# Adaptive-norm weights loaded in another order, and the shift's product added behind the convolution of the recurrence branch

## The chip, the cores and the metric

The kernel runs on one core of a Trainium2 chip. The metric is device time in microseconds (us) of one execution. TensorE (PE) multiplies matrices and transposes, VectorE (DVE) and ScalarE (ACT) work on rows, GpSimd (POOL) scales attention rows, and SyncE (SP) issues the loads of weights. Everything is float32.

## What is computed

Two transformer blocks run one after the other on 256 rows of width 1024; the first has two layers, the second two more with a mixture of experts. Only the entry of the first layer is touched. There the rows are normalised, scaled and shifted by values made from the condition `c`, and projected:

```python
def adaln(c, w_mod, b_mod):
    mod = jax.nn.silu(c) @ w_mod + b_mod
    return jnp.split(mod, 6, axis=-1)

def modulate(x, g, shift, scale):
    return rmsnorm(x, g) * (1.0 + scale[:, None, :]) + shift[:, None, :]

sh_m, sc_m, g_m, sh_f, sc_f, g_f = adaln(c, mod_w, mod_b)
h = modulate(x, norm_mix, sh_m, sc_m)
(a_gate, a_x, q, kc, vc, ks, vs, kw, vw, gts) = _split(h @ w_in, IN0_SIZES)
y_a = rg_lru(causal_conv(a_x, conv_w, conv_b), wa, ba, wx, bx, lam) * jax.nn.gelu(a_gate)
```

`causal_conv` is a convolution of width 4 along the rows, with zeros in front of the first row. `a_x` is 512 wide, and its weights are the columns 512 to 1023 of `w_in`.

## The kernel before

The rows are kept turned, as `xT`, `xn` and `hT`: eight chunks of 128 features by 256 rows. Weights come in pieces of up to 2 MB through a ring of six slots. The order of the pieces is written out in `weight_pieces`: SP goes through it, waits where a slot still holds an older piece (`slots_released`), and issues the load. PE calls `use(key)` to wait for a piece and `release()` when it is done with it; the release is sent with the next matmul that carries no other signal. The i-th in0 piece (`("in0", i)`) holds 512 columns of `w_in`: in0_1 is the recurrence branch, in0_3 the compressed keys and values and more, in0_2 the queries, in0_0 the gate, in0_4 the rest. Layer 0's adaLN matrix is 12 pieces of 512 columns: 0 and 1 are the shift, 2 and 3 the scale.

An adaLN piece goes through four engines. PE multiplies it by the condition (`ada_start`, eight matmuls of 32 columns by 512, into a bank of its own from 4 up). ScalarE copies the rows (`ada_pieces`, L1982). PE transposes them in four steps into bank 3 (`ada_columns`), for which VectorE must have read the piece before. VectorE sums them into `mods` and adds the bias (L2539, L2545).

The start runs so. PE turns the input rows. ScalarE squares them, PE sums the squares, ScalarE and VectorE make the root and its inverse, and VectorE scales the rows (L2497, into `xn`). Beside that the four adaLN pieces go their way. VectorE then makes the scale column (`scale_cols`, L2553) and ScalarE makes the modulated rows chunk by chunk (`norm_shift`, L1965): `hT = xn * ac + mod`. PE turns the third group of small vectors (L1111 on), and multiplies in0_1 by `hT` in four tiles of 128 features, eight chunks each (`to_T`). VectorE copies each tile out (L2705) and convolves it at once (L2707, L2710). Then PE does in0_3: two tiles of two groups for the compression, whose results VectorE adds to position terms block by block (L2740), then a key and a value tile interleaved with the compression matmuls. After these come the recurrence's own matmuls, from the convolved `xc`, then in0_2, in0_0 and in0_4. Between the convolutions and the block additions VectorE has a chain of twelve small operations for the recurrence's lambda (L2716 to L2731), for which ScalarE provides an exponential and a logarithm (L2069 to L2071).

Of the kernel before, what the change touches and what calls it, by code (L numbers as in the profile page):

```python
# [22 lines left out]
ACT = mybir.ActivationFunctionType  # L23
# [3 lines left out]
P = 128  # L27
D = 1024
DC = D // P
T = 256  # L30
# [58 lines left out]
def ada(matrix, first=0, end=12):  # L89
    return [("ada", matrix, s) for s in range(first, end)]  # L90
# [5 lines left out]
    "start": ada(0, 0, 4),  # L96
# [47 lines left out]
def weight_pieces():  # L144
    out = list(ADA_AT["start"])
    out += [("in0", 1), ("in0", 3), ("lru",), ("cmp",), ("in0", 2), ("in0", 0), ("in0", 4)] + ADA_AT["lru"]
    out += [("out", 0, 0), ("out", 0, 1)]
    out += ffn_pieces(0) + ADA_AT["norm1"]
    out += [("in1", s) for s in (2, 3, 0, 1)] + [("out", 1, 0), ("out", 1, 1)]
    out += ffn_pieces(1)  # L150
    for layer in range(2):
        for _ in ("ctx", "x") if layer == 0 else ("both",):
            out += [("in2", layer, s) for s in (1, 2, 0)]
            out += [("mla", layer), ("tab",), ("out2", layer, 0), ("out2", layer, 1)]
        for g in range(NG):
            out += [("moe", layer, kind, g, s) for kind in range(3) for s in range(4)]
    return out


def program(nc, A):  # L160
    ctx = ExitStack()
    with ctx:
# [180 lines left out]


# [51 lines left out]
        ada_total = len(ADA_AT["start"] + ADA_AT["lru"] + ADA_AT["norm1"]) \  # L396
# [283 lines left out]
        def _(pe):  # L680
# [29 lines left out]
            def from_dve():  # L710

                n["from_dve"] += 1
                pe.wait_ge(dve_made_for_pe, n["from_dve"])
# [40 lines left out]
            def release():  # L754
                owed.append(1)
# [315 lines left out]
            def ada_start(key):  # L1071

                w = use(key).rearrange("p (c n) -> p c n", c=DC)
                b = banks[4 + n["ada"]]
                for c in range(DC):
                    j = c % 4
                    mm(b[32 * j:32 * j + 32, :], csil[:, c, :], w[:, c, :], start=(c < 4), stop=(c >= 4),
                       signal=ada_rows if c == DC - 1 else None)
                release()
                if n["ada"] > n["turned"]:  # L1080
                    ada_columns()
                    n["turned"] += 1
                n["ada"] += 1
                ada_log.append(key[1:])
# [11 lines left out]
            ada_start(ADA_AT["start"][0])  # L1096
# [5 lines left out]
            for key in ADA_AT["start"][1:3]:  # L1102
                ada_start(key)
            for key in ADA_AT["start"][3:]:
                ada_columns()
                n["turned"] += 1
                ada_start(key)
            ada_columns()
            n["turned"] += 1
# [3 lines left out]
            for i in range(2):  # L1113
                turn(b[:, 384 + i * 32:416 + i * 32], pe_rows[:, i * P:(i + 1) * P],
                     pe_to_dve if i == 1 else None)


            w = use(("in0", 1)).rearrange("p (c n) -> p c n", c=DC)
            for m in range(LC):
                b = bank_for_dve()  # L1120
                to_T(b[:, 0:T], w, m * P, P, signal=pe_to_dve)
            release()
            w = use(("in0", 3)).rearrange("p (c n) -> p c n", c=DC)
            for m in range(2):
                b = bank_for_dve()
                for g in range(2):
                    o = m * P + g * HD
                    to_T_halves(b[:, g * T:(g + 1) * T], (w, w), (o, o), pe_to_dve if g else None)

# [12 lines left out]
            pe.wait_ge(dve_made_for_pe, n["from_dve"] + LC + 1)  # L1142
# [4 lines left out]
            pe.wait_ge(dve_made_for_pe, n["from_dve"] + LC + 2)  # L1147
# [6 lines left out]
            release()  # L1154
            for m in range(LC):
                b = bank_for_act()
                from_dve()
# [744 lines left out]
        def _(act):  # L1902
# [71 lines left out]
            def ada_pieces(count):  # L1974
                for _ in range(count):
# [5 lines left out]
                    rows = banks[4 + k] if k < len(ADA_AT["start"]) else banks[2]  # L1981
# [81 lines left out]
            ada_pieces(len(ADA_AT["start"]))  # L2063
# [3 lines left out]
            norm_shift(hT, xn, lambda c: mod(0, 0, c), lambda c: ac(0, c))  # L2067
            from_dve()
            link(nc.scalar.activation(lam[:, 0:4], vec("l0_lru_lambda", 0, 4), ACT.Abs))  # L2069
# [385 lines left out]
        def _(dve):  # L2455
# [239 lines left out]
            ada_pieces(ADA_AT["start"])  # L2695
            link(scale_cols(0, 0, 1, gain="l0_norm_mix"))
            dve.drain().then_inc(dve_made_for_act, 1)
            b = job()
# [3 lines left out]
            link(nc.vector.memset(axp[:, :, 0:3], 0.0))  # L2702
            for m in range(LC):
                b = job()
                nc.vector.tensor_copy(axp[:, m, 3:], b[:, 0:T]).then_inc(dve_read, 1)  # L2705
                dve.wait_ge(dve_read, n["dve"])
                link(ts_(xc[:, m, :], axp[:, m, 0:T], vec("l0_conv_w", m), vec("l0_conv_b", m),  # L2707
                         ALU.mult, ALU.add))
                for k in range(1, 4):
                    ins = stt(xc[:, m, :], axp[:, m, k:k + T], vec("l0_conv_w", 4 * k + m), xc[:, m, :],  # L2710
                              ALU.mult, ALU.add)
                    if k < 3:
                        link(ins)
                ins.then_inc(dve_made_for_pe, 1)
# [576 lines left out]
```

## Time and profile before

| | us |
|---|---|
| median of 3 runs | 1678.06 |
| lowest and highest run | 1672.56 and 1679.4 |
| span of the profiled execution | 1675.7 |
| PE busy in it | 1557.6 |
| VectorE busy | 695.0 |
| ScalarE busy | 347.3 |

The span runs from the first to the last instruction of one execution that the profiler recorded; the page gives no other time for that execution. Times within it are microseconds from its start. "PEld" is PE's loading of the stationary operand, which overlaps with its matmuls, "PEclk" the share of PE's full clock that was granted, and "SPq" SP's queue of instructions. An arrow `<-` names what ended a wait.

### The profile page before, as it was taken

Reading aid. Unit: us, or ns where it says so; the run is one execution under the profiler, and the core shown is the slowest. Engines: PE = TensorE matmul, PEld = TensorE weight load, DVE = VectorE, ACT = ScalarE, POOL = GpSimd, SP = SyncE. Lnnn points to the kernel's source line nnn. Section 1 sums busy time; section 2 is a strip of 40 time slices with the busy share of each in tenths; the row PEclk is TensorE's granted clock in tenths of the full one; section 3 lists DMA queues with packets and bytes.
Section 4 is the critical chain, followed back from the end, with each engine's and each line's share of the span. In section 5 each row is a group of like instructions: output and inputs, shape, how many; then the busy total and the mean of one; then the engine's idle time right before and its main releaser. Section 6 shows DMA issues by size and latency. Waiting matters only on the chain.

```text
span 1675.7 us, 22597 instructions
## 1 busy us (share of the span) xinstructions
PE 1557.6 (93%) x9541; PEld 1123.0 (67%) x9541; DVE 695.0 (41%) x1635; ACT 347.3 (21%) x811; POOL 96.6 (6%) x113
## 2 busy tenths in 40 slices
PE   6998999999999999999999999999999999996656
PEld 3785788888776788888887878744544776842212
DVE  2334377777416378877433134402212334310011
ACT  3144310000114330010124243310010334211100
POOL 0003200000002310000011102000000002000000
PEclk8999999999999999999999999899999999998988
DMA  9568579996583268669363244499999444789997
GB/s 354 175 232 284 207 278 352 344 341 244 195 241 124 86 219 310 233 247 335 127 226 111 73 151 178 175 403 409 409 409 397 174 151 168 283 349 409 409 409 306
DMA packets 167705, 441.02 MB, mean 263 GB/s; under 512 B 7690, under 2 KB 19636, under 8 KB 167604
## 3 DMA queue, kind: packets, MB, share of 16 engines
q1 hardware_dynamic: 166800, 439.12, 70.4%
q8 instruction: 76, 1.25, 0.3%
q10 hardware_dynamic: 804, 0.45, 0.1%
q14 instruction: 25, 0.20, 0.0%
HBM read 438.51 MB, written 1.05 MB: 262 GB/s over the span
## 4 chain that ended last, share of the span: by engine, by line
PE 77%; DMA 11%; issue 3%; ACT 3%; POOL 2%; PEld 1%; DVE 1%; SPq 1%; ACTq 0%; PEldq 0%; DVEq 0%
PE bank L688 74%; DMA ring<-in_w_down 4%; DMA scr<-in_w_gate 3%; DMA ring<-in_w_up 3%; PE bank L699 2%; POOL scr L2424 2%; PEld bank L688 1%; DMA ring<-in_l_mod_w 1%; SPq L621 1%; PE bank L744 1%; ACT scr L2027 0%; ACTq L2189 0%; ACT hT L1965 0%; ACT brow L1982 0%; DVE scr L2491 0%
## 5 line engine op out<-in xcount | busy, mean ns | idle before, releaser
L688 PE MATMUL bank<-hT,ring 128*128 128x256 f32 (+1 forms) x2416 | 477.8, 383 | 4.9 <-ACT hT L1965 3.8
L688 PEld LDWEIGHTS bank<-hT,ring 128*128 128x128 f32 (+1 forms) x2416 | 384.3, 177 | 83.5 <-issue 11.9
L688 PE MATMUL bank<-scr,ring 128*128 128x256 f32 (+3 forms) x1764 | 378.4, 377 | 2.0 <-DVE mods L2590 1.1
L688 PEld LDWEIGHTS bank<-scr,ring 128*128 128x128 f32 (+2 forms) x1764 | 311.9, 186 | 54.9 <-issue 9.8
L2572 DVE SCALAR_TENSOR_TENSOR scr<-scr,csil 128x512 f32<-128x512 f32 x420 | 293.6, 752 | 3.2
L688 PE MATMUL bank<-scr 128*32 128x512 f32 (+8 forms) x1504 | 202.6, 427 | 15.7 <-ACT scr L2392 3.8
L688 PE MATMUL bank<-ring,scr 128*32 128x512 f32 (+2 forms) x1408 | 179.7, 588 | 19.9 <-DMA ring<-in_w_down 13.6
L688 PEld LDWEIGHTS bank<-scr 128*32 128x32 f32 (+4 forms) x1504 | 123.8, 153 | 89.3 <-issue 74.0
L688 PEld LDWEIGHTS bank<-ring,scr 128*32 128x32 f32 (+2 forms) x1408 | 68.2, 118 | 121.0 <-issue 87.7
L2424 POOL TENSOR_SCALAR scr<-scr,small 128x256 f32<-128x256 f32 (+2 forms) x88 | 79.8, 926 | 1009.5 <-DVE small L2627 855.1
L1993 ACT ACTIVATE scr<-bank 128x256 f32<-128x256 f32 x44 | 16.9, 384 | 376.8 <-PE bank L688 376.8
L688 PE MATMUL bank<-scr,ctxT 128*32 128x512 f32 (+1 forms) x336 | 55.6, 663 | 27.9 <-DMA scr<-in_w_up 17.8
L3180 DVE TENSOR_TENSOR brow<-brow,bank 128x512 f32<-128x512 f32 x12 | 7.9, 685 | 144.5 <-ACT brow L2387 144.5
L2600 DVE TENSOR_TENSOR scr<-scr,bank 128x256 f32<-128x256 f32 x44 | 18.4, 418 | 118.0 <-ACT scr L1993 117.9
L688 PEld LDWEIGHTS bank<-scr,ctxT 128*32 128x32 f32 (+1 forms) x336 | 20.3, 136 | 61.4 <-issue 26.7
L699 PE MATMUL bank<-tab,scr 128*128 128x128 f32 (+1 forms) x261 | 42.6, 295 | 13.3 <-DMA scr<-in_x 6.7
L2513 DVE SCALAR_TENSOR_TENSOR xT<-bank,mods,xT 128x256 f32<-128x256 f32 x48 | 22.8, 483 | 71.3 <-PE bank L688 71.3
L688 PEld LDWEIGHTS bank<-ring,hT 128*128 128x128 f32 x288 | 46.1, 191 | 7.4 <-issue 3.1
L688 PE MATMUL bank<-ring,hT 128*128 128x256 f32 (+3 forms) x288 | 51.0, 317 | 0.0
L2377 ACT COPY scr<-bank 128x256 f32<-128x256 f32 x12 | 4.1, 375 | 221.6 <-PE bank L699 221.6
L2027 ACT ACTIVATE scr<-bank,small 128x256 f32<-128x256 f32 (+2 forms) x88 | 43.2, 498 | 30.5 <-DVE small L2639 22.7
L699 PEld LDWEIGHTS bank<-tab,scr 128*128 128x128 f32 (+1 forms) x261 | 30.7, 149 | 27.4 <-issue 13.0
(307 smaller groups left out, 1085.6 us busy)
## 6 DMA issues: line engine op xcount, KB each, us to landing
ring<-in_w_down SPq DMA_DIRECT2D x25, 2048.0 KB, 23.8
scr<-in_w_ada SPq DMA_DIRECT2D x23, 2048.0 KB, 9.5
ring<-in_w_gate SPq DMA_DIRECT2D x23, 2048.0 KB, 15.5
scr<-in_w_up SPq DMA_DIRECT2D x19, 2048.0 KB, 22.7
scr<-in_l_mod_w SPq DMA_DIRECT2D x14, 2048.0 KB, 15.7
ring<-in_w_up SPq DMA_DIRECT2D x13, 2048.0 KB, 16.4
ring<-in_l_mod_w SPq DMA_DIRECT2D x10, 2048.0 KB, 12.0
ring<-in_l_ffn_wg SPq DMA_DIRECT2D x10, 2048.0 KB, 13.6
```

The lines of the kernel that those rows point to most:

```text
L621: sp.dma_start(dst, src).then_inc(slot_loaded[slot_of[k]], 16)
L688: ins = nc.tensor.matmul(out, lhsT, rhs, start=start, stop=stop, skip_group_check=True)
L699: ins = nc.tensor.transpose(out, in_, ident[0:k, 0:k])
L744: nc.tensor.matmul(b[:, 0:T], ones[:, :], tab[:, 0:T], start=True, stop=True, skip_group_check=True)
L1993: nc.scalar.activation(sil[:, k % 2, :], banks[k % 2][:, 0:T], ACT.Silu)\
L2027: ins = nc.scalar.activation(pr_[:, u % 2, g, s * nk:(s + 1) * nk], banks[4 + u % 2 * 2 + g][:, s * nk:(s + 1) * nk], ACT.Exp, bias=negs[: ...
L2377: nc.scalar.copy(pgT[s], next_bank()[:, 0:T]).then_inc(xs_ready, 1)
L2424: ins = nc.gpsimd.tensor_scalar(p_, p_, inverses[:, u % 2, g, s:s + 1], None, ALU.mult)
L2513: ins = stt(dst[:, c, :], banks[4 + c // 2][:, (c % 2) * T:(c % 2 + 1) * T], gate(c), dst[:, c, :], ALU.mult, ALU.add)
L2572: ins = stt(acc, w, silu_c, acc, ALU.mult, ALU.add)
L2600: tt(actT[:, f % 4, :], sil[:, k % 2, :], banks[k % 2][:, T:2 * T], ALU.mult)\
L3180: tt(hid[s], hid[s], banks[2 * s + 1][:, :], ALU.mult).then_inc(hid_ready, 1)
```

## The change

The two scale pieces are loaded first, then in0_1, then the two shift pieces, then in0_3 and the rest as before. ScalarE makes the scaled but unshifted rows into `cT` (a buffer that is needed only later), and in0_1 is multiplied by these. The shift pieces are multiplied between the tiles of in0_1. Then PE multiplies the shift itself through in0_1 (`start_rows` with the shift's columns as the stationary operand), and the row goes through copy and transposes like an adaLN piece. VectorE adds it behind the convolution: row t sees the shift times the sum of the taps that fall on rows from 0 on (`seen_taps`), so that the first three rows have values of their own. The shifted rows `hT` are made for in0_3 and the later pieces. The slots of in0_1 and of both shift pieces are released together behind the shift's product.

```diff
--- before.py
+++ after.py
@@ -93,7 +93,8 @@
 ADA_AT = {
-    "start": ada(0, 0, 4),
+    "scale": ada(0, 2, 4),
+    "shift": ada(0, 0, 2),
     "lru": ada(0, 4, 10),
     "norm1": ada(2, 7, 8),
 }
@@ -142,8 +143,8 @@
 def weight_pieces():
-    out = list(ADA_AT["start"])
-    out += [("in0", 1), ("in0", 3), ("lru",), ("cmp",), ("in0", 2), ("in0", 0), ("in0", 4)] + ADA_AT["lru"]
+    out = ADA_AT["scale"] + [("in0", 1)] + ADA_AT["shift"]
+    out += [("in0", 3), ("lru",), ("cmp",), ("in0", 2), ("in0", 0), ("in0", 4)] + ADA_AT["lru"]
     out += [("out", 0, 0), ("out", 0, 1)]
     out += ffn_pieces(0) + ADA_AT["norm1"]
     out += [("in1", s) for s in (2, 3, 0, 1)] + [("out", 1, 0), ("out", 1, 1)]
@@ -341,6 +342,10 @@
         selector = small[:, 192:195]
         lam = small[:, 64:84]
+        START_BANKS = (4, 5, 6, 7, 4)
+        in0_shift = small[:, 84:88]
+        seen_taps, seen_shift = v3(small, 200, 4, LC), v3(small, 216, 4, LC)
         a0 = Arena(2304)
         axp = a0.take(LC, T + 3)
@@ -393,7 +398,7 @@
         ada_acc = af.take(2, 4, 512)
         ada_slots = [af.take(DC, 512) for _ in range(ADA_SLOTS)]
         ada_ops = [ada_products(layer) for layer in range(2)]
-        ada_total = len(ADA_AT["start"] + ADA_AT["lru"] + ADA_AT["norm1"]) \
+        ada_total = len(START_BANKS) + len(ADA_AT["lru"] + ADA_AT["norm1"]) \
             + sum(len(ops) // 32 for ops in ada_ops)
@@ -1070,18 +1075,22 @@
             def ada_start(key):
-                w = use(key).rearrange("p (c n) -> p c n", c=DC)
-                b = banks[4 + n["ada"]]
+                start_rows(use(key).rearrange("p (c n) -> p c n", c=DC), lambda c: csil[:, c, :])
+                ada_log.append(key[1:])
+            def start_rows(w, column):
+                b = banks[START_BANKS[n["ada"]]]
                 for c in range(DC):
                     j = c % 4
-                    mm(b[32 * j:32 * j + 32, :], csil[:, c, :], w[:, c, :], start=(c < 4), stop=(c >= 4),
+                    mm(b[32 * j:32 * j + 32, :], column(c), w[:, c, :], start=(c < 4), stop=(c >= 4),
                        signal=ada_rows if c == DC - 1 else None)
-                release()
-                if n["ada"] > n["turned"]:
-                    ada_columns()
-                    n["turned"] += 1
                 n["ada"] += 1
-                ada_log.append(key[1:])
+            def start_turn():
+                ada_columns()
+                n["turned"] += 1
             pe.wait_ge(tab_loaded, 16)
             pe.wait_ge(x_loaded, 16)
@@ -1093,39 +1102,58 @@
                 turn(b[:, t * P:t * P + rows], vec_rows[0:rows, t, :], pe_to_dve if t else None)
             from_dve()
             from_act()
-            ada_start(ADA_AT["start"][0])
+            ada_start(ADA_AT["scale"][0])
+            release()
             b = bank_for_act()
             for i in range(DC):
                 sum_squares(b, hT, i)
             n["h"] += 1
             n["fresh"] = True
-            for key in ADA_AT["start"][1:3]:
-                ada_start(key)
-            for key in ADA_AT["start"][3:]:
-                ada_columns()
-                n["turned"] += 1
-                ada_start(key)
-            ada_columns()
-            n["turned"] += 1
+            start_turn()
+            ada_start(ADA_AT["scale"][1])
+            release()
+            start_turn()
+            w = use(("in0", 1)).rearrange("p (c n) -> p c n", c=DC)
+            for m in range(2):
+                b = bank_for_dve()
+                to_T(b[:, 0:T], w, m * P, P, cT, signal=pe_to_dve)
             pe.wait_ge(loads, N_LOADS)
             b = bank_for_dve()
             turn(b[:, 0:third_rows], vec_rows[0:third_rows, 2, :])
             for i in range(2):
                 turn(b[:, 384 + i * 32:416 + i * 32], pe_rows[:, i * P:(i + 1) * P],
                      pe_to_dve if i == 1 else None)
-            w = use(("in0", 1)).rearrange("p (c n) -> p c n", c=DC)
-            for m in range(LC):
-                b = bank_for_dve()
-                to_T(b[:, 0:T], w, m * P, P, signal=pe_to_dve)
-            release()
+            b = bank_for_dve()
+            to_T(b[:, 0:T], w, 2 * P, P, cT, signal=pe_to_dve)
+            ada_start(ADA_AT["shift"][0])
+            b = bank_for_dve()
+            for c in range(DC):
+                mm(b[:, 0:T], w[:, c, 3 * P:4 * P], cT[:, c, :], start=(c == 0), stop=(c == DC - 1),
+                   signal=pe_to_dve if c == DC - 1 else None)
+                if c == 2:
+                    start_turn()
+                    ada_start(ADA_AT["shift"][1])
+                if c == 5:
+                    start_turn()
+            pe.wait_ge(ada_read, n["ada"])
+            start_rows(w, lambda c: mod(0, 0, c).to_broadcast([P, 32]))
+            for _ in range(3):
+                release()
+            n["h"] += 1
+            n["fresh"] = True
             w = use(("in0", 3)).rearrange("p (c n) -> p c n", c=DC)
             for m in range(2):
                 b = bank_for_dve()
                 for g in range(2):
                     o = m * P + g * HD
                     to_T_halves(b[:, g * T:(g + 1) * T], (w, w), (o, o), pe_to_dve if g else None)
+                    if m == 0 and g == 0:
+                        start_turn()
             wl = use(("lru",))
             wc = use(("cmp",)).rearrange("p (i c n) -> p i c n", i=2, c=CMP_STRIDE)
@@ -1139,12 +1167,12 @@
             b = bank_for_act()
             cmp_bank = bank_for_act()
-            pe.wait_ge(dve_made_for_pe, n["from_dve"] + LC + 1)
+            pe.wait_ge(dve_made_for_pe, n["from_dve"] + 2)
             for c in range(DC):
                 mm(b[:, 0:T], w[:, c, 256:256 + P], hT[:, c, :], start=(c == 0), stop=(c == DC - 1),
                    signal=pe_to_act if c == DC - 1 else None)
                 compress(0, 2 * c, 2 * c + 2)
-            pe.wait_ge(dve_made_for_pe, n["from_dve"] + LC + 2)
+            pe.wait_ge(dve_made_for_pe, n["from_dve"] + 3)
             b = bank_for_act()
             for c in range(DC):
                 compress(1, 2 * c, 2 * c + 2)
@@ -1152,9 +1180,9 @@
                     mm(b[:, t * P:(t + 1) * P], hT[:, c, t * P:(t + 1) * P], w[:, c, 384:384 + P],
                        start=(c == 0 and t == 0), stop=(c == DC - 1), signal=pe_to_act if t and c == DC - 1 else None)
             release()
+            from_dve()
             for m in range(LC):
                 b = bank_for_act()
-                from_dve()
                 for i in range(2):
                     for h in range(2):
                         lo = h * HD
@@ -1978,7 +2006,7 @@
                     act.wait_ge(ada_rows, k + 1)
                     if k >= 2:
                         act.wait_ge(ada_cols, k - 1)
-                    rows = banks[4 + k] if k < len(ADA_AT["start"]) else banks[2]
+                    rows = banks[START_BANKS[k]] if k < len(START_BANKS) else banks[2]
                     nc.scalar.copy(brow[:, (k % 2) * 512:(k % 2 + 1) * 512], rows[:, :]).then_inc(ada_copied, 1)
             def ffn(layer):
@@ -2060,12 +2088,18 @@
                 ins = nc.scalar.activation(csil[:, :, i], vec(name, 0, 8), ACT.Silu)
             ins.then_inc(act_made_for_pe, 1)
             norm_sums(xT, std, hT, False)
-            ada_pieces(len(ADA_AT["start"]))
+            ada_pieces(len(ADA_AT["scale"]))
             from_dve()
-            norm_shift(hT, xn, lambda c: mod(0, 0, c), lambda c: ac(0, c))
+            norm_shift(cT, xn, lambda c: 0.0, lambda c: ac(0, c))
+            ada_pieces(len(ADA_AT["shift"]))
+            n["from_dve"] += 1
             from_dve()
+            for c in range(DC):
+                nc.scalar.activation(hT[:, c, :], xn[:, c, :], ACT.Identity, bias=mod(0, 0, c),
+                                     scale=ac(0, c)).then_inc(h_ready, 1)
+            ada_pieces(1)
             link(nc.scalar.activation(lam[:, 0:4], vec("l0_lru_lambda", 0, 4), ACT.Abs))
             link(nc.scalar.activation(lam[:, 4:8], lam[:, 0:4], ACT.Exp, scale=-1.0))
             nc.scalar.activation(lam[:, 8:12], lam[:, 4:8], ACT.Ln, bias=1.0).then_inc(act_made_for_dve, 1)
@@ -2692,26 +2726,53 @@
             dve.drain().then_inc(dve_made_for_act, 1)
             norm_root(std)
             norm_scale(xT, hT, xn, std, None)
-            ada_pieces(ADA_AT["start"])
+            ada_pieces(ADA_AT["scale"])
             link(scale_cols(0, 0, 1, gain="l0_norm_mix"))
             dve.drain().then_inc(dve_made_for_act, 1)
+            def take_branch(m):
+                b = job()
+                nc.vector.tensor_copy(axp[:, m, 3:], b[:, 0:T]).then_inc(dve_read, 1)
+            def convolve(m):
+                link(ts_(xc[:, m, :], axp[:, m, 0:T], vec("l0_conv_w", m), vec("l0_conv_b", m),
+                         ALU.mult, ALU.add))
+                for k in range(1, 4):
+                    link(stt(xc[:, m, :], axp[:, m, k:k + T], vec("l0_conv_w", 4 * k + m), xc[:, m, :],
+                             ALU.mult, ALU.add))
+            nc.vector.memset(axp[:, :, 0:3], 0.0)
+            for m in range(2):
+                take_branch(m)
             b = job()
             nc.vector.tensor_copy(vecs[:, 2 * P:2 * P + third_rows], b[:, 0:third_rows])
             nc.vector.tensor_copy(peT, b[:, 384:448]).then_inc(dve_read, 1)
             dve.drain().then_inc(dve_made_for_act, 1)
-            link(nc.vector.memset(axp[:, :, 0:3], 0.0))
-            for m in range(LC):
-                b = job()
-                nc.vector.tensor_copy(axp[:, m, 3:], b[:, 0:T]).then_inc(dve_read, 1)
-                dve.wait_ge(dve_read, n["dve"])
-                link(ts_(xc[:, m, :], axp[:, m, 0:T], vec("l0_conv_w", m), vec("l0_conv_b", m),
-                         ALU.mult, ALU.add))
-                for k in range(1, 4):
-                    ins = stt(xc[:, m, :], axp[:, m, k:k + T], vec("l0_conv_w", 4 * k + m), xc[:, m, :],
-                              ALU.mult, ALU.add)
-                    if k < 3:
-                        link(ins)
-                ins.then_inc(dve_made_for_pe, 1)
+            dve.wait_ge(dve_read, n["dve"])
+            link(nc.vector.tensor_copy(seen_taps[:, 0, :], vec("l0_conv_w", 12, 4)))
+            for t in range(1, 4):
+                link(tt(seen_taps[:, t, :], seen_taps[:, t - 1, :], vec("l0_conv_w", 12 - 4 * t, 4), ALU.add))
+            convolve(0)
+            take_branch(2)
+            convolve(1)
+            ada_pieces(ADA_AT["shift"])
+            dve.drain().then_inc(dve_made_for_act, 1)
+            take_branch(3)
+            dve.wait_ge(dve_read, n["dve"])
+            convolve(2)
+            convolve(3)
+            n["ada"] += 1
+            dve.wait_ge(ada_cols, n["ada"])
+            nc.vector.tensor_reduce(in0_shift, banks[3][:, :].rearrange("p (j g r) -> p j r g", j=4, g=4)[:, :, 0, :],
+                                    X, ALU.add).then_inc(ada_read, 1)
+            dve.wait_ge(ada_read, n["ada"])
+            link(tt(seen_shift, seen_taps, bc(in0_shift, 1, [P, 4, LC]), ALU.mult))
+            tt(xc[:, :, 3:], xc[:, :, 3:], bc(seen_shift[:, 3, :], 2, [P, LC, T - 3]), ALU.add)
+            tt(xc[:, :, 0:3], xc[:, :, 0:3], seen_shift[:, 0:3, :].rearrange("p t m -> p m t"), ALU.add)
+            dve.drain().then_inc(dve_made_for_pe, 1)
             from_act()
             link(ts_(lam[:, 12:16], vec("l0_lru_lambda", 0, 4), -1.0, 0.0, ALU.mult, ALU.max))
```

## Rows read from the trace of the kernel before

**Rows 1.** The page, busy us of each engine (share of the span) and instructions.

```profile
PE 1557.6 (93%) x9541; PEld 1123.0 (67%) x9541; DVE 695.0 (41%) x1635; ACT 347.3 (21%) x811; POOL 96.6 (6%) x113
```

**Rows 2.** The chain that ended last, up to 160 us: start, us, what.

```profile
33.28 0.18 DVE acol L2553
...
33.54 2.57 ACT hT L1965 x5
36.11 37.23 PE bank L688 x236
...
85.99 44.93 PE bank L688 x330
```

**Rows 3.** Timeline of PE: start, us, engine, line, operation, tiles, [idle before <-what ended it].

```profile
20.89 1.92 PE L688 MATMUL bank<-ring,csil 128*32 128x512 f32 x16
22.75 0.66 PE L699 MATMUL bank<-tab,brow 128*128 128x128 f32 x4
24.13 1.92 PE L688 MATMUL bank<-ring,csil 128*32 128x512 f32 x16 [0.73 <-DMA ring<-in_l_mod_w]
...
29.55 1.92 PE L688 MATMUL bank<-ring,csil 128*32 128x512 f32 x16 [1.25 <-DMA ring<-in_l_mod_w]
...
32.77 0.49 PE L699 MATMUL bank<-tab,scr 46*128 46x46 f32 x3
36.10 31.07 PE L688 MATMUL bank<-hT,ring 128*128 128x256 f32 x194 [2.84 <-ACT hT L1965]
```

**Rows 4.** Timeline of ScalarE.

```profile
21.37 0.58 ACT L1982 COPY brow<-bank 128x512 f32<-128x512 f32 x1
...
33.54 4.04 ACT L1965 ACTIVATE hT<-scr,mods,acol 128x256 f32<-128x256 f32 x8 [1.41 <-DVEq L2697]
...
39.21 1.28 ACT L2071 ACT_TABLE_LOAD   x1
```

**Rows 5.** Timeline of VectorE.

```profile
23.30 2.77 DVE L2497 TENSOR_TENSOR scr<-xT,scr 128x256 f32<-128x256 f32 x8
...
27.37 0.16 DVE L2545 TENSOR_TENSOR mods<-mods,vecs 128x4 f32<-128x4 f32 x1
...
42.34 0.43 DVE L2705 COPY scr<-bank 128x256 f32<-128x256 f32 x1 [8.17 <-PE bank L688]
42.80 0.41 DVE L2707 TENSOR_SCALAR scr<-scr,vecs 128x256 f32<-128x256 f32 x1
43.25 1.53 DVE L2710 SCALAR_TENSOR_TENSOR scr<-scr,vecs 128x256 f32<-128x256 f32 x3
...
52.62 0.42 DVE L2705 COPY scr<-bank 128x256 f32<-128x256 f32 x1 [1.01 <-PE bank L688]
...
54.97 0.16 DVE L2716 TENSOR_SCALAR small<-vecs 128x4 f32<-128x4 f32 x1
...
57.38 0.17 DVE L2731 TENSOR_SCALAR small<-small 128x4 f32<-128x4 f32 x1
59.69 1.74 DVE L2740 TENSOR_TENSOR scr<-bank,small 64x120 f32<-64x120 f32 x8 [2.15 <-PE bank L688]
```

**Rows 6.** Stretches: us, PE busy (instructions), granted clock, DMA share, GB/s.

```profile
26.05:29.55 3.50, 1.26 (x9) 1.00 1.05 387
33.26:36.10 2.84, 0.00 (x1) 0.66 1.05 385
36.10:41.00 4.90, 4.90 (x12) 0.50 1.09 334
...
36.10:42.30 6.20, 6.20 (x18) 0.61 1.07 329
```

**Rows 7.** Waits of SP's queue from 60 to 90 us: total, times, longest us.

```profile
SPq L621 <- PE bank L688: 28.3, 1, 28.3
```

**Rows 8.** The one load issued from 81 to 82 us: size, us to landing.

```profile
ring<-in_l_mod_w SPq DMA_DIRECT2D x1, 2048.0 KB, 7.8
```

**Rows 9.** Groups on VectorE from 90 to 110 us: busy us, mean ns.

```profile
L2745 DVE TENSOR_TENSOR scr<-scr 128x1024 f32<-128x1024 f32 x1 | 1.2, 1226 | 23.0 <-ACT scr L2091 23.0
```

## The prediction

> **What bounds the kernel now.** I read the page first: TensorE (PE) is busy for 93% of 1675.7 us [rows 1]. So a change at the start is worth what it takes from PE's own path there, and no more. The chain in order of time shows that path: after the fourth adaLN piece, whose product begins at 29.55 [rows 3], come its row copy, transposes and columns, then the scale column, five chunks of the modulated rows on ScalarE, and from 36.11 us a run of matmuls without a gap [rows 2]. The timeline of PE shows what is in front of it: each piece's product waits for its own load (24.13, 29.55), PE has long holes, and in0_1 begins at 36.10 [rows 3]. Two things could set 36.10: ScalarE had put out its first chunk by 34.1 [rows 4], so the load of in0_1, fifth of the 2 MB pieces, came last. The pieces come about 5.4 us apart (24.13 to 29.55), so up to 36 us the kernel is a queue of loads with some 2 us of PE work hung on each.
>
> A gain at the start is kept if nothing later has a fixed time. SP's queue shows that: after the first loads it stands 28.3 us waiting for PE to free a slot [rows 7], and every later load is issued behind such a release. All that follows moves with PE, so the sum can be made at one point: the first matmul of in0_3. Before, that is the end of in0_1's fourth tile, which VectorE picks up at 52.62 [rows 5].
>
> **Loads and the earlier start.** In the new order in0_1 is third, and the third piece was used at 24.13 [rows 3]. The two scale pieces are first and second. Their path: the row copy of piece one ends at 21.95 [rows 4]; its transposes take 0.66 (22.7); the second product takes 1.92 (24.6) and its copy 0.58. The second turn cannot go before VectorE has read the first, and VectorE is in the row scaling until 26.07 [rows 5], so it goes at 26.4 to 27.1 and the second piece's columns are done near 27.53, where the second piece's were before [rows 5]. The scale column and the hand-over take 0.26 (33.28 to 33.54 [rows 2]), the first chunk 0.58: PE starts in0_1 near 28.5 instead of 36.1, a head start of 7.6 us. in0_1 has been there for 3 us or more, even if it should take a microsecond longer than an adaLN piece.
>
> **What that start has to pay.** Four tiles of in0_1: one at full clock takes 3.43 us (52.62 less 42.34, by three [rows 5]). The first cannot go faster than ScalarE's eight chunks, 4.04 us [rows 4]; before it took 6.2, at a mean clock of 0.61 [rows 6]. Its bounds are 4.0 and 6.2. I take 4.0: PE's longest holes there are 1.8 us (24.6 to 26.4) and 1.4 (27.1 to 28.5), nearer to the hole of 1.25 in front of 29.55, through which the clock stayed at 1.00, than to the 2.84 us one at 33.26, in which it fell [rows 3, 6].
>
> What used to lie in the shade of the loads is now between the tiles: the transposes of the third vector rows and of pe (0.49 [rows 3]), two shift products (2 x 1.92) and their two turns (2 x 0.66). New are the shift's product through in0_1 (eight matmuls of the shape of an adaLN piece, 1.92) and its turn (0.66). Sum from 28.5: 4.0 + 10.3 + 0.49 + 3.84 + 1.32 + 1.92 + 0.66 = 22.5, so in0_3 in effect begins at 51.0 (the last turn lies in the middle of in0_3's first tile) against 52.6: **1.6 us gained**. Of 7.6 us of head start and 2.2 us of a quicker first tile, 8.2 go to work that had been free.
>
> The new waits between these: copy (0.6) of the first shift piece is covered by three chunks of the fourth tile (1.3 us), copy and the first piece's reading by the next three, the last reading (0.4) by the last two (0.86). Should that cover fail, each costs 0.6 or less. The shifted rows for in0_3 come from ScalarE behind the last shift column: from near 48.3, eight chunks in 4.04; PE wants the first at 50.4 and the others 0.9 apart or less (a tile of in0_3 takes 7.07 us in sixteen such steps, 52.62 to 59.69 [rows 5]), so none is late. in0_3 itself keeps its place as sixth.
>
> **VectorE and ScalarE.** The four convolutions keep their size (2.0 us for a tile: a first product of 0.41 and a group of 1.53 [rows 5]). Two of them now wait behind the shift columns, so the last ends near 53. Then the fifth turn (54.6), a reduce, a small product, one addition over 128x1012 priced by the nearest, 1.23 us for 128x1024 [rows 9], and a small one: done near 56.5. Behind it stand the lambda chain (2.6 us, 54.97 to 57.55 [rows 5]) and the block addition of in0_3's first tile, which would start at 59.1, 1 us after its tile is ready (58.2). PE first asks for it after in0_3's second tile, near 65, and it takes 1.74 [rows 5]: 4 us are left, so it costs nothing. The recurrence's matmuls need the convolution only after in0_3 and the compressions. ScalarE's lambda operations with their two table loads of 1.28 [rows 4] move behind the shifted rows and the fifth row copy, 53.0 to 56.3, just in time for VectorE's 56.5.
>
> **Slots.** in0_1's slot comes free only behind the shift's product, near 51, and with it those of the two shift pieces. in0_2, in0_0 and in0_4 are queued on SP behind that wait. in0_2 is then issued some 8 us later than before; a 2 MB load into an idle queue took 7.8 us [rows 8], so it is there near 59, and PE wants it near 84 (85.99 before [rows 2]). Hidden with 25 us to spare.
>
> **Rivals.**
> A, the forecast: small gain, 1678.06 - 1.6 = 1676.5 us.
> B, the clock takes the rest: with PE busy for only 3.2 of the 7.5 us before 28.5 the clock falls, as it fell in the hole at 33.26 and stayed at half for 4.9 us [rows 6]. Tile 0 then costs up to 6.2 again, the sum is 0.6 us slower than before: 1678.7. For it: the two holes with only one turn between. Against it: 26.05 to 29.55, where PE was busy for 1.26 of 3.5 us at 1.00 [rows 6].
> By the Trainium skill (TensorE: Matmul & The Clock Gate, Part 1: The HAM clock gate) the default state is throttled and only activity lifts it, which speaks against a start with so little work in front; by that rule the first tile is at 1.2 GHz and B's time holds, while the rows named bear out both sides.
> C, the other side: VectorE becomes late. It decides from 4 us behind the plan at 59.1; if the chain of convolutions, shift and lambda ran at twice its 10 us, PE would wait near 65 for 6 us and the net is 4 to 5 us slower, 1683; only with a second such wait would it pass 0.5%.
> D, the head start is kept: if the shift work fell wholly into holes, 7.6 us would stay, 1670.5. Against it: after 28.5 no hole is left on PE to put it in.
> E, the loads did not matter at all and only work was added: 0.6 + 1.92 + 0.66, about 3 us slower, 1681. Against it: the load of in0_1 visibly ends the wait at 36.1.
>
> **How the numbers follow.** The span is 1675.7; the page gives no other time for that execution. The runs shown are 1672.56 to 1679.4 with the median 1678.06, so what lies around the span is within their spread, and I count from the median. 0.5% is 8.4 us, about what a measurement of this kernel can tell from no change; the forecast is a fifth of it. Chances: A 0.45, B 0.35, C 0.05, D 0.06, E 0.09. A, B and E are within 0.5%; so is most of C and of D. Faster by more than 0.5% 0.06, same 0.89, slower 0.05: the tails are what I may have missed in C and D, and the spread of runs. The predicted time is A's, 1676.5. The range takes in B, D's edge and most of E, with the runs' own spread of a few us to each side: 1671 to 1682.
>
> **What would show it.** in0_1's first matmul near 28.5 us; its first tile in 4.0 us at a clock of 1.00 (A) or near 6 at 0.5 (B); tiles and shift products without holes to 50.4; in0_3 from then; the block additions not late; in0_2 landing near 59 with no wait by PE at 84; all later stages earlier by the same one or two microseconds. Wrong would be: a hole on PE in front of in0_3 (shifted rows late), one near 65 (VectorE late), or a later stage that moves by more than in0_3 did.

## The result and the profile after

| | median, us | lowest and highest | runs |
|---|---|---|---|
| before | 1677.39 | 1672.09 and 1679.40 | 9 |
| changed | 1683.45 | 1681.73 and 1685.54 | 9 |

The ratio is 1.0040 (95% interval 1.0028 to 1.0053): the change costs 6 us where 1.6 us of gain were forecast, and 1683.45 lies above the range given. In a second comparison (below) the ratio was 1.0026 (1.0005 to 1.0047).

The timeline of PE in the changed kernel, columns as in [rows 3]:

```profile
13.78 3.64 PE L693 MATMUL bank<-ring,csil 128*32 128x512 f32 x16 [2.61 <-ACT csil L2088]
17.36 4.53 PE L693 MATMUL bank<-hT,ones 128*128 128x256 f32 x16
22.93 0.66 PE L704 MATMUL bank<-tab,brow 128*128 128x128 f32 x4 [1.04 <-ACT brow L2010]
23.52 1.92 PE L693 MATMUL bank<-ring,csil 128*32 128x512 f32 x16
27.42 0.63 PE L704 MATMUL bank<-tab,brow 128*128 128x128 f32 x4 [1.98 <-DVE mods L2579]
29.40 8.77 PE L693 MATMUL bank<-ctxT,ring 128*128 128x256 f32 x32 [1.35 <-ACT ctxT L1993]
...
42.33 1.92 PE L693 MATMUL bank<-ring,csil 128*32 128x512 f32 x16
...
46.12 1.93 PE L693 MATMUL bank<-ring,csil 128*32 128x512 f32 x16
...
50.77 1.92 PE L693 MATMUL bank<-ring,mods 128*32 128x512 f32 x16
52.62 3.67 PE L693 MATMUL bank<-hT,ring 128*64 128x256 f32 x32
56.22 0.66 PE L704 MATMUL bank<-tab,brow 128*128 128x128 f32 x4
```

The change does what it says. in0_1 begins 6.7 us earlier than in [rows 3], the shift pieces and the shift's product follow in the places foreseen, and no hole stands between 29.4 us and in0_3. Yet in0_3 begins at the same 52.62 at which VectorE picked up the last tile before [rows 5], and its first tile has another turn to carry.

VectorE took the first tile at 34.75 and began the block additions at 61.31:

```profile
34.75 0.42 DVE L2735 COPY scr<-bank 128x256 f32<-128x256 f32 x1 [5.84 <-PE bank L693]
...
50.95 0.42 DVE L2735 COPY scr<-bank 128x256 f32<-128x256 f32 x1 [0.57 <-PE bank L693]
...
57.40 1.21 DVE L2773 TENSOR_TENSOR scr<-scr,small 128x1012 f32<-128x1012 f32 x1
...
61.31 1.73 DVE L2801 TENSOR_TENSOR scr<-bank,small 64x120 f32<-64x120 f32 x8
```

The larger part of the loss is elsewhere. In the chain of the changed kernel the run of matmuls from in0_2 to in0_4, which stands last in [rows 2], is:

```profile
86.83 51.54 PE bank L693 x330
```

It begins 0.84 us later than before (85.99), and its 330 matmuls take 51.54 us where the same 330 took 44.93: 6.6 us more, with nothing waited for. The stretches say why (columns as in [rows 6], with VectorE's, ScalarE's and GpSimd's busy time between):

```profile
112.00:114.00 2.00, 2.00 (x17) 1.73 (x15) 0.60 (x3) 0.38 (x1) 0.00 (x0) 1.00 1.05 387
114.00:116.00 2.00, 2.00 (x10) 1.71 (x10) 0.91 (x4) 0.00 (x0) 0.00 (x0) 0.65 1.05 388
116.00:118.00 2.00, 2.00 (x6) 1.65 (x5) 0.00 (x0) 0.00 (x0) 0.00 (x0) 0.50 0.23 83
...
126.00:128.00 2.00, 2.00 (x9) 1.82 (x9) 0.54 (x3) 0.00 (x0) 0.00 (x0) 0.50 1.05 409
...
130.00:132.00 2.00, 2.00 (x7) 1.78 (x8) 0.00 (x0) 0.00 (x0) 0.00 (x0) 0.50 0.04 15
```

The clock fell to 0.50, the 1.2 GHz level, twice, while PE was busy for 2.00 of every 2.00 us. Before, these times had 1.00:

```profile
114.00:116.00 2.00, 2.00 (x11) 1.74 (x11) 0.59 (x3) 0.00 (x0) 0.00 (x0) 1.00 0.78 288
...
126.00:128.00 2.00, 2.00 (x16) 1.77 (x16) 0.81 (x4) 0.58 (x2) 0.00 (x0) 1.00 0.78 295
```

What PE did ahead of the first fall, in the changed kernel:

```profile
111.85 0.38 PE L693 MATMUL bank<-scr,tab 128*128 128x128 f32 x2
112.16 1.06 PE L693 MATMUL bank<-scr 64*128 64x15 f32 x8
113.15 0.49 PE L693 MATMUL bank<-scr,tab 128*128 128x128 f32 x2
113.57 1.06 PE L693 MATMUL bank<-scr 64*128 64x15 f32 x8
114.56 5.41 PE L693 MATMUL bank<-hT,ring 128*128 128x256 f32 x16
```

Score matmuls of 15 columns; then a tile of in0_0 that takes 5.41 us where the tile at 38.68 took 3.72. The second fall, near 125, comes in in0_4, among the gate products of 24 columns. Of these 7.4 us (0.84 and 6.6) the execution gives some 1.7 back near 558 (an estimate): there the kernel before had a fall of its own, a mean clock of 0.57 over the 4 us from 556 to 560, so 0.43 x 4, and the changed one has none. The spans differ by 4.6; the last microsecond of that account I did not follow.

### The profile page after: what moved, and what is told of

It is laid out like the page before. It is cut to its first block, busy times and chain, and to the rows that moved or that the text cites. A ratio compares the mean times of both kernels' runs of the same rounds, so it can differ in the third digit from the quotient of the medians.

```text
span 1680.3 us, 22657 instructions
## 1 busy us (share of the span) xinstructions
PE 1565.3 (93%) x9561; PEld 1128.1 (67%) x9561; DVE 697.3 (41%) x1643; ACT 350.7 (21%) x820; POOL 96.5 (6%) x113
## 4 chain that ended last, share of the span: by engine, by line
PE 78%; DMA 10%; issue 3%; ACT 2%; POOL 2%; DVE 2%; PEld 1%; SPq 0%; ACTq 0%; PEldq 0%; DVEq 0%
PE bank L693 75%; DMA ring<-in_w_down 4%; DMA scr<-in_w_gate 3%; PE bank L704 3%; DMA ring<-in_w_up 3%; POOL scr L2458 2%; PEld bank L693 1%; PE bank L749 1%; SPq L626 0%; DMA scr<-in_x 0%; DVE scr L2525 0%; ACT scr L2055 0%; ACTq L2223 0%; ACT scr L2220 0%; ACT scr L2234 0%
## 5 line engine op out<-in xcount | busy, mean ns | idle before, releaser
L693 PE MATMUL bank<-hT,ring 128*128 128x256 f32 (+1 forms) x2352 | 466.4, 384 | 2.1 <-ACT hT L1993 1.0
L693 PEld LDWEIGHTS bank<-hT,ring 128*128 128x128 f32 (+1 forms) x2352 | 373.0, 177 | 79.2 <-issue 12.6
L693 PE MATMUL bank<-scr,ctxT 128*32 128x512 f32 (+1 forms) x336 | 55.4, 659 | 28.5 <-DMA scr<-in_w_up 18.4
## 6 DMA issues: line engine op xcount, KB each, us to landing
scr<-in_w_up SPq DMA_DIRECT2D x19, 2048.0 KB, 22.5
```

What stands on the lines that cost most here:

```text
L693: ins = nc.tensor.matmul(out, lhsT, rhs, start=start, stop=stop, skip_group_check=True)
```

## The experiments

Twelve runs were made, two of them repeats. Theory P is that granted clock in the thin matmuls of 97 to 137 us carries the loss, and that their place in time decides whether it falls there; its rivals are named in the expectations. `stay_busy(k)` is a helper that both kernels have: k matmuls of 128x256 on PE into a bank that is free, whose result nobody reads.

**b_pause2, b_pause4, b_pause8.** The kernel before, with nothing but a delay ahead of in0_3:

```diff
+            stay_busy(2)      # 4, 8
             w = use(("in0", 3)).rearrange("p (c n) -> p c n", c=DC)
```

> The kernel before with two extra matmuls of 128x256 (0.43 us each at full clock) in front of in0_3, so that everything from there on starts 0.86 us later, about where the changed kernel starts it (0.8 to 0.9 us later than before). Nothing of the change is in it. Theory P (place: the changed kernel's loss comes from granted clock in the thin matmuls near 112 to 136 us, and only where these fall in time decides): 1681 to 1684, with the clock at 0.5 in part of 112 to 136. Theory S (something in the changed start costs): before + 0.9, 1678.3. Theory L (the falls near 112 to 136 are luck of a single execution and the loss of about 6 us has another cause): before + 0.9.

> The kernel before with four such matmuls in front of in0_3, 1.7 us later from there on. Theory P: not before + 1.7, but anything from -4 to +8 as the clock in the thin stretches goes, and to be read off the granted clock. Theories S and L: before + 1.7, 1679.1.

> The kernel before with eight such matmuls in front of in0_3, 3.4 us later. Theory P: again a time that does not rise in line with the delay, down to before + 0 or up to before + 9, with the clock near 112 to 136 to match. Theories S and L: before + 3.4, 1680.8.

**after_again.** The changed kernel with no edit.

> The changed kernel once more, nothing altered, for a second profile. Theories P and S: 1681 to 1686 again, and for P the clock falls between 112 and 136 us again. Theory L: 1681 to 1686 with full clock between 112 and 136 us, and the delay against before arises elsewhere.

| kernel | later by, us | median, us | above 1681.3 us | the 330 matmuls, profiled |
|---|---|---|---|---|
| before, all comparisons | 0 | 1677.4, 1677.4, 1677.8, 1677.0 | 17 of 110 | 44.93 |
| b_pause2 | 0.86 | 1678.80 | 0 of 10 | 44.93 |
| b_pause4 | 1.7 | 1681.90 | 6 of 10 | 46.62 |
| b_pause8 | 3.4 | 1680.07 | 2 of 10 | 53.14 |
| changed, both comparisons | | 1683.45, 1682.25 | 14 of 19 | 51.54, 44.93 |

The four medians of before are those of the comparisons with 9, 31, 35 and 35 runs. 1681.3 us was chosen after the runs, in a gap: no run of before lies between 1680.07 and 1681.38. The 14 of 19 are 9 of 9 in the first comparison and 5 of 10 in the second. The last column is read from the chain in one profiled execution of each kernel. That of b_pause8:

```profile
89.94 53.14 PE bank L688 x330
```

and that of the changed kernel's second profile:

```profile
87.31 44.93 PE bank L693 x330
```

No one theory took all of this. P's figure for b_pause2 was wrong: it stayed near where a delay of 0.86 us puts it. P's range for b_pause4 was so wide that a hit says little. By the medians the delays do not add up in line: 1.7 us of delay cost 4.5, 3.4 us cost 2.7. By the intervals that is barely shown: b_pause4's ratio of 1.0029 (1.0012 to 1.0046) just leaves out the 1.0010 of its delay, and b_pause8's 1.0012 (0.9993 to 1.0031) takes in the 1.0020 of its own. Nor is the delay what places a single execution: in the profiles in0_2 began 1.55, 0.93 and 3.95 us later than before (87.54, 86.92 and 89.94 against 85.99).

The second profile of the changed kernel shows that the fall is not the same in each execution of one kernel: the same 330 matmuls took 44.93 us in one and 51.54 in the other. The execution with 44.93 took 1677.59 us in all, as the kernel before does; theory L had expected 1681 to 1686 with full clock there. The executions of one kernel differ by more than I had allowed for: 1669.99 to 1686.59 us for the kernel before, over its 110. Theory L was right that a fall is a matter of the single execution, and wrong that the loss has another cause. P stands, as far as so few runs can show it, as a matter of shares: a place in time goes with a likelihood of these falls, not with a fall.

What ties the falls to the whole time is the set of all fourteen profiled executions. In four of them the 330 matmuls took 51.48 us or more (the changed kernel's first, b_pause8, and below b_warm and a_pause4), and these have the four longest spans, 1680.3 to 1684.4 us. In the other ten they took 44.93 to 47.3, and the spans are 1673.1 to 1678.6.

**b_spread, a_spread.** In both kernels the thin matmuls are put one by one between the wide ones, so that there is no row of them for the clock to fall in:

```diff
             for m in range(LC):
                 b = bank_for_act()
-                to_T(b[:, 0:T], w, m * P, P, signal=pe_to_act)
...
+                for c in range(DC):
+                    mm(b[:, 0:T], w[:, c, m * P:(m + 1) * P], hT[:, c, :], start=(c == 0), stop=(c == DC - 1),
+                       signal=pe_to_act if c == DC - 1 else None)
+                    if m < 2 and 8 * m + c < 14:
+                        gate(8 * m + c)
+                    if m >= 2:
+                        for i in range(10 * (m - 2) + c * 10 // 8, 10 * (m - 2) + (c + 1) * 10 // 8):
+                            score(i)
```

The edit is cut at the dots: `gate(i)` is one gate product and `score(i)` one matmul of the score groups, and the rows in which they stood before are taken out.

> The kernel before, with the thin matmuls of 97 to 127 us (four groups of scores, 128x15 each, and the sixteen gate products of 128x24) put one by one between the 128x256 matmuls of in0_0's tiles, instead of in rows of their own; the same work and result. Theory P (the loss is granted clock in the thin stretch): no fall of the clock between 100 and 137 us, and the runs that lie near 1682 for the kernel before go away: median 1673 to 1676. If the clock has no part in it: 1677, as before.

> The changed kernel with the same spreading of thin matmuls. Theory P: its excess over the kernel before shrinks to what in0_3 starts later, about 1 us over the spread kernel before: 1674 to 1677, with no fall of the clock between 100 and 137 us. Theory S (the changed start costs by itself, whatever happens at 112 us): 5 us above the spread kernel before stay, 1678 to 1681.

Measured: b_spread 1679.01 us (1677.43 to 1680.27, 12 runs), ratio 1.0000 (0.9981 to 1.0018); a_spread 1675.94 (1674.84 to 1680.89, 12 runs), ratio 0.9995 (0.9977 to 1.0013). The granted clock from 97 to 137 us was 1.00 in both profiles, where the changed kernel had 0.83; here the changed kernel and then a_spread (us, PE busy, granted clock, DMA share, GB/s):

```profile
97.00:137.00 40.00, 40.00 (x230) 0.83 0.59 211
97.00:137.00 40.00, 39.22 (x258) 1.00 0.60 211
```

No run of either is above 1681.3. The changed kernel's excess is gone: it is not above the unchanged one but 3 us below it by the medians, 1.3 by the means (1677.6 and 1678.9), which with two groups in a_spread's runs (seven near 1675.5, five near 1680.5) I do not read as a gain. The mean granted clock of the whole run goes with these groups: 0.977 to 0.979 in the five long ones, 0.982 or 0.983 in six of the seven short ones (0.973 in the seventh). Theory S, a cost in the changed start itself that would keep 5 us between the two, is out. The median expected for b_spread, 1673 to 1676, was too low: I missed the spreading's own price. The chain of b_spread from in0_2 to in0_4:

```profile
85.08 39.57 PE bank L688 x278
124.65 0.02 issue
124.67 7.72 PE bank L688 x52
```

47.3 us at full clock, 2.4 more than the 44.93 of the old order: here the thin matmuls cost more between wide ones than in rows. That this is why b_spread has no gain on the kernel before is likely, not shown.

**a_warm, a_both.** The changed kernel with its three holes ahead of in0_1 filled; a_both has the spreading too.

```diff
+            stay_busy(2)
             start_turn()
             ada_start(ADA_AT["scale"][1])
             release()
+            stay_busy(4)
             start_turn()
+            stay_busy(3)
```

> The changed kernel with nine extra 128x256 matmuls on PE in its three holes ahead of in0_1 (2, 4 and 3 of them), whose result nobody reads. If the first tile of in0_1 is slow because the clock fell in these holes, it now takes 4.0 to 4.5 us at a clock of 1.00 and in0_3 in effect starts at 51.5 to 52.5 us, about 1.5 us before the changed kernel: median 1680 to 1682 if the falls at 112 to 136 us stay as they are. If the slow tile has another cause: 5.4 us or more for it, and no gain.

> The changed kernel with both: filled holes and spread thin matmuls. Theory P with the tile's clock: 1 to 2 us under the spread changed kernel and level with or under the spread kernel before: 1672 to 1675. If neither matters: 1682.

The timeline of PE in a_warm:

```profile
20.78 1.03 PE L749 MATMUL bank<-tab,ones 128*128 128x256 f32 x4
...
24.42 2.00 PE L749 MATMUL bank<-tab,ones 128*128 128x256 f32 x8
26.47 0.63 PE L704 MATMUL bank<-tab,brow 128*128 128x128 f32 x4
26.94 1.46 PE L749 MATMUL bank<-tab,ones 128*128 128x256 f32 x6
28.46 7.14 PE L693 MATMUL bank<-ctxT,ring 128*128 128x256 f32 x32
...
50.05 3.67 PE L693 MATMUL bank<-hT,ring 128*64 128x256 f32 x32
```

The first two tiles now take 7.14 us instead of 8.77, VectorE takes the first at 32.19, 3.7 us after its start, at a granted clock of 1.00, and with the later turn in0_3 in effect begins at 50.7. That is the forecast's own 51.0, with 1.9 us gained on before. The median was 1676.83 (1671.62 to 1680.70, 12 runs), ratio 0.9990 (0.9974 to 1.0007), under the 1680 to 1682 that went with falls as in the changed kernel: here the 330 matmuls took 46.62 us, and no run is above 1681.3. a_both came to 1678.79 (1676.73 to 1679.42), ratio 1.0007 (0.9991 to 1.0022), over the 1672 to 1675 expected and not under a_spread; the spreading's price is in it.

**b_warm, a_warm_again.** The same remedy without the change, and a second sample of a_warm.

```diff
+            stay_busy(6)
             w = use(("in0", 1)).rearrange("p (c n) -> p c n", c=DC)
             for m in range(LC):
```

> The kernel before with six extra 128x256 matmuls (2.6 us, unread result) in its own hole ahead of in0_1, at 33.3 us, and nothing of the change. If half of the first tile's 6.2 us is the clock: tile 0 in 3.4 to 4 us, in0_3 from about 50 us, 2.5 us before the kernel before and about where the changed kernel with filled holes has it (50.7): 1675 to 1676. Then the clock alone gives what the change was to give. If the tile waits for something else: 52.6 and 1678.

> The changed kernel with filled holes once more, beside the kernel before with its hole filled: a second sample of runs and a second profile. Expected in0_3 in effect near 50.7 us again, and a median of 1676 to 1678.

b_warm had 1676.48 us (1674.34 to 1684.02, 12 runs), ratio 1.0003 (0.9987 to 1.0020). Its profile shows that the edit can miss its aim: the clock had fallen before the filler came, the filler itself ran at half speed and ended after the load had landed.

```profile
34.77 5.49 PE L744 MATMUL bank<-tab,ones 128*128 128x256 f32 x12
40.05 22.30 PE L688 MATMUL bank<-hT,ring 128*128 128x256 f32 x138
```

in0_1 began at 40.05 instead of 36.1. So it says nothing on what the first tile would take at full clock; that experiment failed, and a median near the 1675 to 1676 expected is luck. Its chain shows something else:

```profile
87.62 51.54 PE bank L688 x330
```

The kernel before, with filler only, has the changed kernel's 51.54 us; 3 of its 12 runs are above 1681.3. a_warm_again: 1678.34 (1674.15 to 1681.91), ratio 1.0006 (0.9991 to 1.0021), in0_3 in effect at 50.4, the 330 matmuls in 46.62 us as in a_warm. Together the two a_warm samples have 2 of 24 runs above 1681.3. Neither they nor any other version measurably beats the kernel before.

**a_pause2, a_pause4.** The changed kernel with the delays of the first group.

> The changed kernel with two extra 128x256 matmuls in front of in0_3, 0.86 us later from there on. Theory P: the share of runs above 1681 (14 of 19 for the changed kernel) goes another way than the delay; median between 1676 and 1686. Theory S: all runs 0.9 us longer, median 1684.

> The changed kernel with four such matmuls, 1.7 us later. Theory P: a share of slow runs of its own again, and a median that may be under that of the changed kernel in spite of the added work. Theory S: median 1685.

a_pause2: 1679.37 us (1677.76 to 1683.96), ratio 1.0016 (1.0000 to 1.0031), 2 of 12 above 1681.3, the 330 matmuls in 44.93. a_pause4: 1680.00 (1677.05 to 1686.57), ratio 1.0020 (1.0003 to 1.0037), 5 of 12, 51.48 in the profile. More work in front, and both medians lie 2 us and more under those of the changed kernel (1683.45, 1682.25). S's 1684 and 1685 are wrong again. The intervals overlap with that of the changed kernel's second comparison, so by the ratios the gain of the delay is not certain. The shares of long runs speak for it in a_pause2 (2 of 12 against 14 of 19, or 5 of 10 in the second comparison) and not in a_pause4 (5 of 12). That a delay makes the changed kernel faster is not shown.

## Why the prediction was wrong

**The first tile of in0_1.** "I take 4.0": this step failed, and its other bound, rival B, held. It took 5.35 us in one profile of the changed kernel (29.40 to 34.75, mean clock 0.69) and 6.78 in the other (28.45 to 35.23, 0.54); with the holes filled it took 3.7 at 1.00, so a_warm shows that the clock was the cause. The nearest row by length of hole was the wrong one to go by: I compared each hole alone, and before this fall PE had three (1.04, 1.98 and 1.35 us in the first profile) with a turn, a product and a turn between them. The rule of the Trainium skill that I set against my choice (TensorE: Matmul & The Clock Gate, Part 1: The HAM clock gate), that the throttled state is the default and activity lifts it, agrees with the trace here (0.69 and 0.54).

**The start at 28.5.** Off by 0 to 0.9 us: 28.45 in the second profile, 29.40 in the first. What I had not counted: with the load no longer in front, the sums of squares are on the path, and they varied: 4.53 us in the first profile, 4.04 in the second, 3.72 in the kernel before. Single ones took up to 796 ns in the first, most 379; the granted clock reads 1.00 there, so the cause is open. The wait for the load had hidden that.

**The shift's work.** From the end of the first tile to in0_3 the sum was 17.9 us (22.5 less the first tile and the last turn); measured 34.75 to 52.62, 17.87. Right, as were the covers: no hole in it, the shifted rows in time. With both terms above, in0_3 is in effect 0.7 to 1.1 us later than before instead of 1.6 earlier. a_warm shows that the sum holds once its one wrong term is put right.

**VectorE, ScalarE and the slots.** Hidden, as foreseen. VectorE is 2.2 us later than planned (61.31 for 59.1) and its additions end at 63.0, nearly 5 us before PE's first compression matmul at 67.9. in0_2 is issued at 53.30, 10.8 us later than before (42.51) where I had said some 8, and lands at 61.14; PE takes it at 86.83 without a wait for it. Rivals C, D and E did not come to pass.

**"All that follows moves with PE."** This is the step that misses most. The loads do follow PE. But the same matmuls do not take the same time at another place: the stretch with the thin ones of scores and gates keeps PE busy and yet may cost 1.7, 6.6 or 8.2 us of granted clock (46.62, 51.54, 53.14 less 44.93). The prediction's own sign of being wrong, "a later stage that moves by more than in0_3 did", is what came: 0.84 us at in0_2, 7.45 behind in0_4 (138.91 against 131.46). I had looked at the clock only where PE had holes, and took the page's PE row of 9s for a sign of full speed. Shown: where the 6.6 us of the profiled execution lie, that the excess goes when the thin matmuls no longer stand in a row, and that the longest profiled executions are those with such a fall, with the change or without. By shares: 14 of 19 runs of the changed kernel against 17 of 110 are above 1681.3 us, more than 1 us of later start can make: all 110 runs moved by 1 us would still have 17 there. That place decides the share rests on b_pause4 (6 of 10) and is less sure.

**Left open.** Why the place that the change gives to the thin stretch is a bad one more often than that of the kernel before; the experiments suggest that place matters, not which places are good. The start of the thin stretch alone does not decide: with in0_2 at 87.54 (b_pause2) and 87.75 (a_pause2) the 330 matmuls took 44.93 us, at 87.62 (b_warm) 51.54. The two groups of a_spread's runs differ in mean granted clock; where in the execution is open, since only a long one was profiled.

The forecast of no change beyond 0.5% was right by the figure (0.40%, interval 0.28 to 0.53) and not by its reasoning, which had no term for this loss. The sign and the range were wrong: the range allowed for a few microseconds of spread around a sum, while the granted clock in one stretch alone moved the time of an execution by up to 8.2 us.

## What to carry to other kernels

An early start is worth only what the engine can do with it: here PE was given 6.7 us and spent them on 8.2 us of work that the wait for loads had covered, and on a first tile partly at half clock. Price the first tile behind a stretch in which PE is mostly idle at half clock unless filler shows otherwise, and count as exposed every step that the removed wait had hidden. Where a kernel has rows of very narrow matmuls, compare the time of the same group of matmuls across executions before believing a difference of some 0.5%.

## What the runs showed of the hardware

The clock fell while PE was busy without a gap: 2.00 of 2.00 us, with 0.50 granted from 126 to 134 us, behind score matmuls of 15 columns and among gate products of 24. With the same matmuls put between wide ones it did not fall there (1.00 from 97 to 137 us in b_spread and a_spread). The Trainium skill (TensorE: Matmul & The Clock Gate, Why this matters for your kernels) names idle gaps between bursts as what drops the clock in mid-kernel; here the profile shows none, and the measurement decides. Executions of one program differ in this: 44.93 and 51.54 us for the same 330 matmuls.

A 128x256 ScalarE chunk with a scale column and a constant bias took less time than with a bias column too, by groups in the changed kernel:

```profile
L2100 ACT ACTIVATE hT<-scr,mods,acol 128x256 f32<-128x256 f32 x8 | 4.0, 588 | 1.8 <-DVEq L2761 1.8
L1993 ACT ACTIVATE ctxT<-scr,acol 128x256 f32<-128x256 f32 x8 | 3.3, 494 | 2.7 <-DVEq L2731 2.7
```

0.49 us a chunk instead of 0.59, and 3.3 us for all eight instead of 4.0. So the filled first tile could take 3.7 us, under the 4.0 that the eight shifted chunks had set as its floor. The Trainium skill (ScalarE: Activation LUTs, What ACT_TABLE_LOAD costs) says that each operand of one value per partition adds about 93 ns to an activation; 588 less 494 agrees. Drawn on before, it would have put the floor of the first tile lower than I had it.
